# Expert layers in runs of 32 slots, with plain float32 products on unsplit weights

## The edit

The slots are divided into 12 runs of 32. Runs 0 to 3 belong to groups 0 to 3; the next seven are given out by the groups' sizes (their groups are in a table of seven numbers, e_ord), and the twelfth stays empty, but is multiplied too. The weights are laid out anew in 96 units of 1 MB a layer: a unit holds, for one expert of each of the four groups, 128 rows by 512 columns. A step takes one unit and makes twelve plain float32 products, one a run, each a tile of 32 columns of TensorE; three banks take four tiles each. For each of the four experts there are 16 steps up and 8 steps down. The products of runs 4 to 10 read their group's part of the unit from a slab, into which ScalarE copies three runs and VectorE four, each from an address that a register holds; there are three slabs. The float32r parts of the gathered tokens are summed in the bank and kept as one float32 tensor; no expert weight is split. The results of an expert are added up in a tensor in SBUF. The loads of a layer no longer read a register. In the longer hunks below the removed lines, which stand in the functions shown above, are left out.

```diff
 N_SLOT = 3 * P
-HALF_AT = 5 * P // 2
+RUN = 32
+N_EXTRA = 7
+N_UNIT = 96
+N_RING = 6
...
+        unit_raw = [sb(f"unit_raw{u}", [P, N_GRP, T2], F32, raw_at + u * N_GRP * T2 * 4) for u in range(N_RING)]
...
+        y_hi = sb("y_hi", [P, 3, D], F32R, h_at)
+        y_acc, y_lo = sb("y_acc", [P, 3, D], F32, h_at + 3 * D * 4), sb("y_lo", [P, 3, D], F32R, h_at + 3 * D * 4)
...
-        back = e("back", [P, 4, T1], F32R)
-        gate = e("gate", [P, 3, N_EXP])
+        xg = e("xg", [P, KT, N_SLOT])
...
+        slab_at = [split_at + x * N_EXTRA * T2 * 4 for x in range(2)] + [e.pos[0]]
+        slabs = [sb(f"slab{x}", [P, N_EXTRA, T2], F32, at) for x, at in enumerate(slab_at)]
...
-        MOE_STEPS = []
-        for x in range(E_GRP):
-            y = x + E_GRP
-            MOE_STEPS += [("up", x, c) for c in range(4)] + [("up", y, 0), ("up", y, 1), ("down", x, 0), ("up", y, 2), ("up", y, 3),
-                                                             ("down", x, 1), ("down", y, 0), ("down", y, 1)]
-        for x in range(2 * E_GRP, N_EXP):
-            MOE_STEPS += [("up", x, c) for c in range(4)] + [("down", x - 1, c) for c in range(2) if x > 2 * E_GRP]
-        MOE_STEPS += [("down", EXP_LAST, c) for c in range(2)]
-
-
-        MOE_LOADS = [0, 1] + [12 * x + n for x in range(E_GRP) for n in (2, 3, 6, 9, 4, 5, 12, 7, 8, 13, 10, 11)]
-        MOE_LOADS += range(12 * E_GRP + 2, len(MOE_STEPS))
-        MOE_PAIR = (1, 2, 0)
+        N_STEP, J_STEPS, DOWN_AT = N_UNIT, N_UNIT // E_GRP, 16
+        TURN_AFTER = {10: 0, 17: 1}
+        GATE_AT = {8: 0, 16: 1}
+        COPIES_A = 3
 
 
...
             def moe(l):
 
-                sp.wait_ge(*W("routed", "order", at=f"moe{l}"))
-                _, turns = nc.values_load_multi_w_load_instructions(
-                    e_ord[0:1, 0:N_GRP], engines=[mybir.EngineType.SP], min_val=0, max_val=N_GRP - 1,
-                    skip_runtime_bounds_check_because="a group's number out of four, made by the router")
-                for m in MOE_LOADS:
-                    kind, x, c = MOE_STEPS[m]
-                    load((f"moe{l}", m), A["w_experts"][l, turns[x // E_GRP], x % E_GRP, c if kind == "up" else 4 + c])
+                for u in range(N_UNIT):
+                    if u < N_RING:
+                        sp.wait_ge(sem(f"raw_done{u}"), uses_before[l][u] + 1)
+                    else:
+                        sp.wait_ge(*W("product", ("step", u - N_RING), at=f"moe{l}"))
+                    sp.dma_start(unit_raw[u % N_RING].rearrange("p g n -> p (g n)"), A["w_experts"][l, u])\
+                        .then_inc(*T(unit_sem(u), u, 16, stage_of=f"moe{l}"))
 
...
                 pe.wait_ge(*W("tokens", 7))
                 for j in range(KT):
-                    for x in range(2):
-                        if 2 * j + x >= 7:
-                            key, of = gathered((2 * j + x - 7) // 2, (2 * j + x - 7) % 2)
-                            pe.wait_ge(*W(key, of))
-                        for t in range(2):
-                            mm = pe.matmul(gather_bank(j, x)[:, 0:N_SLOT], tok_h[x][:, t, P * j:P * j + P], place[:, t, :],
-                                           start=(t == 0), stop=(t == 1))
-                        mm.then_inc(*T("product", ("gather", j, x)))
+                    if j == KT - 1:
+                        pe.wait_ge(*W("gathered", 3))
+                    for t in range(2):
+                        for x in range(2):
+                            mm = pe.matmul(gather_bank(j)[:, 0:N_SLOT], tok_h[x][:, t, P * j:P * j + P], place[:, t, :],
+                                           start=(t == 0 and x == 0), stop=(t == 1 and x == 1))
+                    mm.then_inc(*T("product", ("gather", j)))
                 if rows:
                     rows.put()
...
+                def turned(j, half):
+                    for b in range(3):
+                        pe.wait_ge(*W("acted", (j, half, b)))
+                    for t in range(2):
+                        for b in range(3):
+                            f = 2 * half + t
+                            mm = pe.transpose(psum[6 + t][:, P * b:P * b + P], e_act[:, b, P * f:P * f + P], ident)
+                    mm.then_inc(*T("product", ("turned", j, half)))
+
+                def experts(s):
+
+                    j, at = step_at(s)
+                    unit, kk = unit_raw[s % N_RING], s % 2
+                    pe.wait_ge(*W(unit_sem(s), s))
+                    if at < DOWN_AT:
+                        half, k = at // 8, at % 8
+                        of, begins, ends = xg[:, k, :], k == 0, k == KT - 1
+                        if s < KT:
+                            pe.wait_ge(*W("gathered", max(s, 2)))
+                        if k == 0 and j:
+                            pe.wait_ge(*W("y_kept", (j - 1, half, 2)))
                     else:
+                        pair, half = divmod((at - DOWN_AT) // 2, 2)
+                        of, begins, ends = e_turned[:, 2 * pair + kk, :], pair == 0 and kk == 0, pair == 1 and kk == 1
+                        if half == 0 and kk == 0:
+                            pe.wait_ge(*W("turned_a", (j, pair)))
+                            pe.wait_ge(*W("turned_v", (j, pair)))
+                    for b in range(3):
+                        if b == 1:
+                            pe.wait_ge(*W("copied_a", s))
+                            pe.wait_ge(*W("copied_v", s))
+                        for q in range(4):
+                            run = 4 * b + q
+                            w = unit[:, run, :] if b == 0 else slabs[s % 3][:, run - N_GRP, :] if run < N_GRP + N_EXTRA else unit[:, q, :]
+                            mm = pe.matmul(up_bank(half, b)[RUN * q:RUN * q + RUN, :], of[:, RUN * run:RUN * run + RUN], w,
+                                           start=begins, stop=ends, skip_group_check=True)
+                    mm.then_inc(*T("product", ("step", s)))
+
+                for s in range(N_STEP):
+                    experts(s)
+                    j, at = step_at(s)
+                    if at in TURN_AFTER:
+                        turned(j, TURN_AFTER[at])
+                    if s == 0 and rows:
                         rows.turn()
+                    if s == 3:
                         if rows:
                             pe.wait_ge(*W("ada_col", rows.name, at="ada"))
                         spread_gates()
                 for j in range(KT):
                     if j % 4 == 0:
+                        pe.wait_ge(*W("y_ready", j // 4))
+                    if j == KT - 1:
+                        pe.wait_ge(*W("x_ready", 0))
+                    o = spread_bank(j)[:, 0:T1]
+                    for b in range(3):
+                        for x, y in enumerate((y_hi, y_lo)):
+                            mm = pe.matmul(o, y[:, b, P * j:P * j + P], back[:, b, :], start=(b == 0 and x == 0), stop=(b == 2 and x == 1))
+                    mm.then_inc(*T("product", ("spread", j)))
...
+                runs = []
+
+                def copies(s):
+
+                    act.wait_ge(*W(unit_sem(s), s))
+                    if s >= 3:
+                        act.wait_ge(*W("product", ("step", s - 3)))
+                    for n, run in enumerate(runs):
+                        ins = act.activation(slabs[s % 3][:, n, :], unit_raw[s % N_RING][:, run, :], ACT.Copy)
+                    ins.then_inc(*T("copied_a", s))
+
...
+                def silus(j, half):
+                    act.wait_ge(*W("product", ("step", J_STEPS * j + 8 * half + 7)))
+                    for b in range(3):
+                        act.activation(quads[:, b, 0:T1], up_bank(half, b)[:, 0:T1], ACT.Silu).then_inc(*T("silu", (j, half, b)))
+
+                def y_upper(half):
+                    for b in range(3):
+                        act.wait_ge(*W("y_kept", (E_GRP - 1, half, b)))
+                        act.activation(y_hi[:, b, T2 * half:T2 * half + T2], y_acc[:, b, T2 * half:T2 * half + T2], ACT.Copy).then_inc(*T("y_upper", (half, b)))
+
+                for s in range(N_STEP):
+                    j, at = step_at(s)
+                    if at in GATE_AT:
+                        silus(j, GATE_AT[at])
+                    if at - 1 in TURN_AFTER:
+                        half = TURN_AFTER[at - 1]
+                        act.wait_ge(*W("product", ("turned", j, half)))
+                        act.activation(e_turned[:, 2 * half, :], psum[6][:, 0:N_SLOT], ACT.Copy).then_inc(*T("turned_a", (j, half)))
+                    if s + 2 < N_STEP:
+                        copies(s + 2)
+                y_upper(0)
+                y_upper(1)
+                split_hi(following, (("step", N_STEP - 1), name))
...
+                ranks = psum[0][:, 0:8].rearrange("p (t g) -> p t g", t=2)
+                step(dve.tensor_tensor(e_more, psum[0][:, 8:12].unsqueeze(2).broadcast_to([P, N_GRP, N_EXTRA]),
```

(177 more changed lines are left out.)

218 lines of the change are left out of this document (18 added, 200 removed).

## The computation

```python
def _grouped_moe(h, w_router, router_bias, w_gu, w_down):
    scores = jax.nn.sigmoid(xt @ w_router)                    # 256 tokens, 16 experts in 4 groups of 4
    biased = (scores + router_bias).reshape(n_tok, 4, 4)
    g_sel = jnp.argmax(jnp.sum(lax.top_k(biased, 2)[0], axis=-1), axis=-1)   # one group a token
    in_grp = jnp.take_along_axis(biased, g_sel[:, None, None], axis=1)[:, 0]
    _, local_idx = lax.top_k(in_grp, 2)                       # two experts of the group
    ...
    gu = xblk @ w_gu[e]                                       # 1024 -> 2 x 512
    act = jax.nn.silu(gu[:, :512]) * gu[:, 512:]
    yb = act @ w_down[e]                                      # 512 -> 1024
    ...
    y = segment_sum(yb[dest] * sorted_w[:, None], sorted_tok) # weighted sum back to the tokens
```

## The kernel as it stood

| | |
|---|---|
| time, median of 3 runs | 2830.82 us (2828.89 to 2834.25) |
| span of the profiled execution | 2828.8 us |
| TensorE busy | 2762.9 us, 98% of the span |
| VectorE busy | 1737.3 us, 61% |
| ScalarE busy | 1164.2 us, 41% |
| GpSimd busy | 158.0 us, 6% |
| moved by DMA | 539.61 MB, mean 191 GB/s |
| loads of expert weights | 192 of 1024 KB |

### One profiled run, no edit

One profiled execution on the slowest core, in us unless ns is written; L12 is line 12 of the kernel. 1 busy time (PEld: TensorE's weight loads), 2 busy tenths in 40 slices (PEclk: granted clock), 3 DMA queues, 4 the chain that ended last, 5 costly groups with the idle time before them and its releaser, 6 DMA issues.

```text
span 2828.8 us, 37763 instructions
## 1 busy us (share of the span) xinstructions
PE 2762.9 (98%) x15696; PEld 2267.5 (80%) x15696; DVE 1737.3 (61%) x2531; ACT 1164.2 (41%) x1585; POOL 158.0 (6%) x146
## 2 busy tenths in 40 slices
PE   8999999999899998999999999999999999999999
PEld 7887778786767786888888678888888888886898
DVE  4564368657533787746663577837678467646544
ACT  3453357535433664222342564222342222436544
POOL 0000000000000000000030222000030000301000
PEclk9999999999999999999999999999999999999999
DMA  9667789747487994544424112434425344251452
GB/s 364 258 236 285 283 305 375 298 152 283 174 291 268 342 357 161 189 136 160 160 75 141 46 46 111 168 134 180 144 86 215 131 164 161 85 157 60 151 191 105
DMA packets 77322, 539.61 MB, mean 191 GB/s; under 512 B 8688, under 2 KB 8944, under 8 KB 16736
## 3 DMA queue, kind: packets, MB, share of 16 engines
q1 hardware_dynamic: 75728, 530.92, 51.4%
q0 software_dynamic: 1424, 6.28, 0.8%
HBM read 536.12 MB, written 1.05 MB: 190 GB/s over the span
## 4 chain that ended last, share of the span: by engine, by line
PE 90%; DVE 4%; ACT 2%; DMA 2%; issue 1%; SPq 0%; POOL 0%; DVEq 0%; ACTq 0%
PE bank L1438 10%; PE bank L1440 9%; PE bank L1439 9%; PE bank L1113 8%; PE bank L1316 4%; PE bank L1478 4%; PE bank L1480 4%; PE bank L1479 4%; PE bank L1318 4%; PE bank L1317 4%; PE bank L1341 2%; PE bank L1649 2%; PE bank L1343 2%; PE bank L1308 2%; PE bank L1342 2%; PE bank L1039 2%
## 5 line engine op out<-in xcount | busy, mean ns | idle before, releaser
L2418 DVE TENSOR_TENSOR w_lo<-raw,w_hi 128x2048 fp32r<-128x2048 f32 (+1 forms) x342 | 751.5, 2199 | 319.8 <-ACT w_hi L1844 318.8
L1844 ACT ACTIVATE w_hi<-raw 128x2048 fp32r<-128x2048 f32 (+1 forms) x342 | 627.8, 1837 | 469.0 <-PE bank L1480 207.1
L1438 PE MATMUL bank<-h_hi,w_hi 128*128 128x512 f32 (+1 forms) x1344 | 487.5, 363 | 4.2 <-DVE h_lo L2670 2.9
L1439 PE MATMUL bank<-h_lo,w_hi 128*128 128x512 f32 (+1 forms) x1344 | 486.3, 362 | 0.0
L1440 PE MATMUL bank<-h_hi,w_lo 128*128 128x512 f32 (+1 forms) x1344 | 486.3, 362 | 0.0
L1438 PEld LDWEIGHTS bank<-h_hi,w_hi 128*128 128x128 f32 x1344 | 254.3, 189 | 43.3 <-issue 4.5
L2470 DVE CUSTOM_DVE_ANT_0 bank<-raw,raw 128x1024 f32<-128x1024 f32 x240 | 286.4, 1257 | 0.0
L1440 PEld LDWEIGHTS bank<-h_hi,w_lo 128*128 128x128 f32 x1344 | 254.2, 189 | 39.2
L1439 PEld LDWEIGHTS bank<-h_lo,w_hi 128*128 128x128 f32 x1344 | 254.3, 189 | 38.8
L2140 ACT ACTIVATE quads<-bank 128x512 f32<-128x512 f32 (+1 forms) x88 | 48.0, 545 | 575.0 <-PE bank L1440 565.0
L1478 PE MATMUL bank<-act_hi,w_hi 128*128 128x512 f32 (+1 forms) x594 | 217.8, 367 | 0.0
(11 more groups left out here) (508 smaller groups left out, 4451.5 us busy)
## 6 DMA issues: line engine op xcount, KB each, us to landing
raw<-in_w_experts SPq DMA_DIRECT2D x192, 1024.0 KB, 6.7
raw<-in_w_ffn_in SPq DMA_DIRECT2D x88, 1024.0 KB, 4.9
raw<-in_w_mods SPq DMA_DIRECT2D x60, 1024.0 KB, 7.5
raw<-in_w_wide SPq DMA_DIRECT2D x60, 1024.0 KB, 4.9
raw<-in_w_ffn_out SPq DMA_DIRECT2D x48, 704.0 KB, 4.1
raw<-in_w_c_in SPq DMA_DIRECT2D x20, 1024.0 KB, 4.9
raw<-in_w_a_in SPq DMA_DIRECT2D x12, 1024.0 KB, 9.8
raw<-in_w_b_in SPq DMA_DIRECT2D x12, 1024.0 KB, 6.4
```

What stands on the lines that cost most here:

```text
L1438: pe.matmul(o, hi[:, f, :], h_hi[:, k, cols], start=(k == 0), stop=False)
L1439: pe.matmul(o, hi[:, f, :], h_lo[:, k, cols], start=False, stop=False)
L1844: act.activation(w_hi[pair_of(k)][:, 0:size], raw_of(k)[:, 0:size], ACT.Copy).then_inc(sem("hi_ready"), 1)
L2418: dve.tensor_tensor(w_lo[pair_of(k)][:, 0:size], raw_of(k)[:, 0:size], w_hi[pair_of(k)][:, 0:size].bitcast(F32), ALU.subtract).then_inc(*r ...
```

## A guess before measuring

TensorE was taken as the bound: about 264 us of steps, some 16 us beside them, perhaps 5 us of stalls, less some 3 us, given as 284 against 329 us a layer; 88 us in all, 2743 us, range 2705 to 2805 us.

## On the chip

The kernel now needs 5.1% less time.

| | before | after |
|---|---|---|
| time, median of the runs | 2830.86 us | 2687.22 us (2683.1 to 2690.09) |
| ratio | | 0.9492, 95% interval 0.9478 to 0.9505 |
| span of the profiled execution | 2828.8 us | 2685.0 us |
| TensorE busy | 2762.9 us | 2629.1 us |
| VectorE busy | 1737.3 us | 1662.9 us |

What follows compares the result with a forecast made beforehand.

Steps and rivals of the forecast that it cites:

- TensorE as the limit: Both expert layers: TensorE is the bound, busy for 295.99 of 296 us of the first before the change.
- four tiles side by side: Expert products: four 32-column tiles run together as in the modulation products, a group with 512 elements taking 0.89 to 0.93 us.
- the step of twelve products: Expert layers: three groups of four tiles take 2.7 to 2.8 us, about 264 us for 96 steps.
- what stands beside the products: Each expert layer: transposes, gates and longer spreading add some 16 us, stalls between engines perhaps 5 us.
- the copies: Each step: VectorE's four at an estimated 0.61 us make 2.4 us, ScalarE's three at 0.60 us make 1.8 us.
- the loads stand right behind TensorE: Expert weights: 1.05 MB a step at 398 GB/s takes 2.63 us, just under the step of 2.7 to 2.8 us.
- the way to the other side: Register-addressed copies cost VectorE about 0.9 us each, a step 3.9 us, the time ends near 2950 us; chance of slower 0.10.
- loads that no longer wait for the router: Expert weight loads: they no longer wait for the router; no separate gain was put on this.

## Afterwards

### Why the prediction was right in its direction and too small in its size

The forecast was 88 us less, 2743 us, with a range from 2705 to 2805 us. Measured were 2687.2 us, 143.6 us less and 18 us below the range. The mechanism was right, with TensorE as the limit and four tiles side by side. What failed were terms of the sum: the step of twelve products was put at 2.7 to 2.8 us and took 2.583 us, and what stands beside the products was put at 21 us a layer and took 12 us.

**The main cause.** Each unit of weights (128 rows by 512 columns of all four groups) is now multiplied with 384 slots instead of 576, because 32-slot runs fit the four groups' sizes more closely than blocks of 128 and 64. Before, a layer had 1152 split products at 0.23 us, 265 us, and 4 x (1.87 + 1.87 + 3.58 + 3.60) = 44 us for the 64-slot block: 309 us. After, it has 96 steps of three groups of four tiles at 0.861 us: 248 us. The difference is 61 us a layer, some 121 us of the 143.6 us. Per 128 slots the plain product is dearer, 0.861 us against 3 x 0.23 = 0.69 us. With four more tiles in every step, that is 512 slots, the kernel took 2848.9 us, 161.6 us more and above the time before the change; the first layer's products took 82.2 us more, where 96 x 0.861 = 82.7 us were added. TensorE's work is paid for in full, and the gain is in the number of slots and not in the form of the product or in the weights that are no longer split.

**The rest of the gain.** From the first product to 534.0 us, with the four spreading products right behind the last one, the first layer took 330 us before, 21 us more than its products; after, it took 258 us, 10 us more than its 248 us of products. These 10 us are mainly eight sets of six transposes at 0.81 us and the gates at 2 us, where before 20 blocks of activations had been turned and part of the spreading had stood among the products. That is 11 us a layer. In the second layer the same stretch took 331 us before and 257 us after. Ahead of the products the second layer's start became 4.2 us shorter (26.5 us before, 22.3 us after, from the norm's square root to the first product), mainly since its first weights are neither waited for (4.9 us before) nor split; in the first layer it became 2.0 us longer, because TensorE's granted clock stood at 0.50 for some 10 us of the routing in this trace, and not in that of the kernel before (last section). Behind them, up to the next stage's first products, both layers lost 2.4 us, because the whole spreading now stands at the end. Together the first layer won 72 - 2.0 - 2.4 = 67.5 us, the second 74 + 4.2 - 2.4 = 75.7 us: 143.2 us.

**Right: TensorE sets the pace before and after, and four tiles run side by side.** With all twelve tiles in the same 32 columns the kernel took 4166.1 us and a step 10.31 us, 3.99 times the 2.583 us. That the modulation products show four abreast with 256 elements was enough to forecast it for 512. The Trainium skill, page "TensorE: Matmul & The Clock Gate", section "Why this matters for your kernels", gives 2.38x for three 32-column tiles of 512 elements, and the same mechanism, an output at PSUM partitions in steps of 32. The trace agrees with the mechanism: four tiles give 3.99 where the page has 2.38 for three.

**Wrong: the size of a step.** The prediction put a group of four at 0.89 to 0.93 us, by adding the overhead of short bursts (0.465 us for 256 elements in a burst of four groups, 0.895 us a pair in bursts of four pairs), and a step at 2.7 to 2.8 us, 264 us a layer. Those pieces of 1.86 us and 3.58 us hold some 0.12 to 0.16 us that are paid once a burst. In a stream of 17 steps a group took 0.861 us, and 96 steps 248 us: 16 us a layer, 32 us in all. The kernel before could have told it, by the difference between a short and a longer burst of the same product (start us, us; L867 modulation, L1308 the 64-column pairs):

```profile
192.93 2.73 PE bank L867 x48
228.35 1.87 PE bank L1308 x8
```

Six groups of four with 256 elements take 2.73 us and four take 1.86 us, so one more costs 0.435 us, and 0.87 us with 512 elements. Two pairs with 512 elements take 1.87 us and four take 3.58 us, so one more costs 0.855 us.

**Wrong: what stands beside the products.** Turning, gates and a longer end were put at 16 us and stalls at 5 us. Measured were 10 us within the stretch, any stall included, and 2.4 us at the end: 9 us a layer less. The chain shows no stall in steady running: the copies, put at 2.4 us a step for VectorE, take 1.42 us, and 0.42 us as a single record. The row they were sized by, a multiplication by a factor of each row, has a mean of 610 ns, but 34 of its 48 take 474 to 500 ns and the others up to 1482 ns; a mean of few and uneven instructions sized all the copies. Besides, the terms of the forecast add up to 264 + 16 + 5 - 3 = 282 us, not the 284 us that it used, and 329 - 284 is 45, not 44. With 1 us more in the stretch before than the forecast's 329 us, and 2 us taken back because the start got 1 us shorter on average where 3 us were forecast, that is 16 + 9 + 2 + 1 + 1 - 2 = 27 us a layer, and 54 of the 56 us by which the forecast missed the time.

**Half right: the loads stand right behind TensorE.** By a rate of 398 GB/s at the kernel's start they were put at 2.63 us a unit, 0.12 us under the forecast step of 2.75 us; against the 2.65 us that a step then took, transposes included, only 0.02 us would have been left. That was a rate seen, not the limit. With two thirds of the products of the third group of four tiles left out, 55 us less work for TensorE a layer, the kernel took 2650.6 us, 18.3 us a layer less, and the loads ran at 419 to 420 GB/s: 2.50 us a unit. So the changed kernel has 0.15 us a step left before its loads bind it. The DMA engines' busy share would not have told: it is 0.99 at the 389 GB/s of the changed kernel and 1.01 at 419 GB/s. The Trainium skill, page "DMA: Bandwidth & Descriptors", section "Where 436 GB/s comes from", has about 358 GB/s as what binds a transfer from HBM; an estimate by that figure puts the loads at 2.93 us a unit, 281 us a layer. The trace differs, and it decides: 389 GB/s and no load on the chain. The same page's section "Measured (HBM→SBUF, 128 partitions, SWDGE, issued from GpSimd)" has 425 GB/s for 16 MB with the pair's other core idle, and that fits the one core that runs here.

**Not borne out: the way to the other side.** With a copy at 0.9 us, because its source is addressed by a register, a step was to take 3.9 us and the kernel 2950 us. Four such copies take 1.42 us, 0.36 us each, the register included. The Trainium skill, page "VectorE: DVE Perf Modes", section "What auto-detection actually checks", has a faster mode for an operation with a single source when source and destination are in SBUF. The trace agrees: a record of 512 elements takes 0.42 us here, against 0.69 us for the copy of 512 elements out of PSUM.

**Small: loads that no longer wait for the router.** With the wait put back the kernel took 2691.7 us, 4.5 us more with overlapping ranges; in the traces the second layer's products start 3.5 us later, and the first's do not.

### What to carry to other kernels

When groups of uneven size are padded to blocks, count the padded work first: a form of product that is a quarter dearer per slot won 5% of the whole time here because finer runs removed a third of the slots. Narrow tiles cost nothing if four of them stand in different columns and are issued as neighbours; take the price of one from a long stream, or from the difference of two bursts of unequal length, not from a short burst whose start and end are in it. Before taking more work from the engine that sets the pace, take some away as a test: here the next bound, the loads, came after 18 us a layer.

### What the runs showed of the hardware that was not expected

**Issue order costs less than it should.** With the same twelve tiles issued three by three in the same columns, a step took 3.66 to 3.81 us instead of 2.58 us, though a product alone in its columns takes 0.86 us. If only the last product of one set and the first of the next overlapped, from step to step too, eight products' times would be paid, 6.9 us. The records started in threes, 0.43 to 0.46 us apart. With all twelve in the same columns none overlapped, so three that start together stand in three sets of columns, and in this order at least two products that were issued earlier still wait then. So TensorE starts products of other columns while earlier ones of a busy set wait, and not just the next one. The Trainium skill, page "TensorE: Matmul & The Clock Gate", section "Step-by-step: what each phase is for", says that products stay in program order and only weight loads are pulled ahead. The records' starts in this run are not in that order. No run here shows by what means this comes about, or why it is three sets and not four.

**The clock fell in one routing and not in another.** Busy times of the first layer's routing (stretch, then busy us and instructions of TensorE, its weight loads, VectorE, ScalarE and GpSimd, then clock, DMA share, GB/s), the changed kernel and then the kernel before:

```profile
172.00:178.00 6.00, 5.98 (x57) 5.03 (x56) 0.48 (x1) 0.59 (x2) 0.45 (x1) 1.00 0.01 3
178.00:183.00 5.00, 3.53 (x33) 2.48 (x32) 3.65 (x10) 3.79 (x8) 0.00 (x0) 1.00 0.83 305
183.00:187.00 4.00, 4.00 (x29) 2.82 (x28) 3.09 (x8) 1.91 (x4) 0.00 (x0) 0.54 0.59 197
187.00:191.00 4.00, 4.00 (x27) 2.62 (x27) 0.00 (x0) 0.00 (x0) 0.00 (x0) 0.50 0.61 225
```

```profile
178.00:183.00 5.00, 3.87 (x40) 2.69 (x44) 4.01 (x11) 3.88 (x7) 0.00 (x0) 1.00 0.86 316
187.00:191.00 4.00, 3.29 (x29) 3.05 (x29) 1.88 (x12) 2.20 (x5) 0.00 (x0) 1.00 0.00 0
```

In the changed kernel the granted clock stood at 0.50 (1.2 GHz) for some 10 us after TensorE had been busy for 3.53 of 5 us; in the kernel before it stayed at 1.00 (2.4 GHz), after 3.87 of 5 us. Through the same routing it fell in the trace with waiting loads too (3.62 of 5 us), and stayed at 1.00 in the traces of the other four variants (3.61, 3.85, 3.85 and 3.97 of 5 us). In those four the layer's first product starts between 202.1 and 202.5 us, and at 206.4 us in the two where the clock fell. So the fall costs about 4 us and comes and goes with the same instructions; without it the first layer's start would have been some 2 us shorter than before the change, not 2 us longer. What decides it is open.
